# Loads and first units of a two-layer encoder trunk reordered: norm rows, weights, x, and two dense units together

## The chip, the cores and the metric

The kernel runs on one core of a Trainium2 chip. The metric is device microseconds of one execution; lower is better. It was timed in three runs, and one more execution was recorded by the hardware profiler. PE is TensorE (matmuls), PEld its weight load, DVE is VectorE, ACT is ScalarE, POOL is GpSimd and SP is SyncE, which here only issues DMAs.

## The reference

One inference step of an encoder trunk of two layers over 512 prompt frames and 32 sample frames (544 columns together), model width 1024, feed-forward width 2816. All is float32.

```python
def trunk(x, ssm0, conv0, gla0, hgrn0, p):
    h = x
    for l in range(DEPTH):                       # DEPTH = 2
        h = h + 0.5 * swiglu(rms_norm(h, p['norm_ffn1'][l]), p['ffn1_w_gu'][l], p['ffn1_w_down'][l])
        u = rms_norm(h, p['norm_mix'][l])
        if l % 2 == 0:
            m, s_ssm, s_conv, s_gla = mixer_ab(u, ssm0[j], conv0[j], gla0[j], p, j)
        else:
            m, s_h = mixer_c(u, hgrn0[j], p, j, lbs[j])
        h = h + m
        h = h + 0.5 * swiglu(rms_norm(h, p['norm_ffn2'][l]), p['ffn2_w_gu'][l], p['ffn2_w_down'][l])
    return rms_norm(h, p['norm_final']), ...     # and the new states

def rms_norm(x, w):
    return x * lax.rsqrt(jnp.mean(x * x, axis=-1, keepdims=True) + EPS) * w

def swiglu(x, w_gu, w_down):
    gate, up = jnp.split(x @ w_gu, 2, axis=-1)
    return (jax.nn.silu(gate) * up) @ w_down
```

The change touches the first few tens of microseconds: the load of x, its norm weights, and the first gate and up columns of the first feed-forward (l0f1). It also moves a little arithmetic on the lower bounds `lb` of the second layer's mixer.

## The kernel before

**Layout and units.** The activations lie transposed in SBUF, as 8 tiles of 128 channels by 544 columns: H (the residual stream), XH and XL (H times the norm weight, split into a high part in the matmul's reduced format and the remainder), and AH and AL likewise for the hidden layer. A dense product is cut into units. A unit is 128 output channels: 8 rows of weights (tiles of 128x128), each used in three products, high weight by XH, high weight by XL, low weight by XH, and each product in two halves of 272 columns. That is 48 matmuls for a unit with 8 rows, added up in one pair of banks of the PSUM tensor PD; unit u uses pair u % 2. The norm's own scale (one number per column, RS) is multiplied in only when the unit is read out, so PE need not wait for it.

**Engines.** For each unit SP loads a 512 KB block of weights into one of four `raw` slots. ACT copies it into `whi` (the high part, `hi`), DVE subtracts to get `wlo` (`lo`), and there are two buffers of each. PE runs the unit and increments `unit_done`; DVE evacuates it times RS (gate into TG, up into TU) and increments `pair_read`; ACT takes the silu, DVE multiplies, and ACT and DVE make AH and AL. Every engine runs its own list in program order, and semaphores order them against each other. `CREDIT = 4` is added to three of the semaphores at the start. Loops (`Fori`) cover repeated units.

**The head.** SP issues the sample rows of x, the four quarters of x (L287 to L289), five small row loads (L295), and then the weights (L300). ACT issues seven small row loads (L585), loads a function table, and waits. These rows are norm weights and the like, one row of 128 numbers per tile; PE turns 128 of them into columns (`vec`) in one transpose, L1980, behind a wait for all seven loads. POOL makes the identity matrix and, later, masks.

PE then turns x tile by tile (`turn_x`, L1983): four transposes for the prompt columns (L1990) and one matmul of 32 rows by a 32x32 identity for the sample (L1991). DVE copies each tile from PSUM into H (`take_x`), ACT makes XH (`first_x`, L593), DVE makes XL (L1247). Between these ACT takes the squares of x per token (`token_squares`, L602), for which all of x must have landed, and copies the first two weight blocks (`first_w`, L597). POOL makes the low parts of those two blocks (L467). PE interleaves: six tiles turned, row 0 of unit 0, tile 6, row 1, tile 7, the other rows of unit 0. Behind unit 0 comes `rms_columns` (L1998): four matmuls and one more with the per-token scales on a diagonal (DG, made by DVE) spread these over all partitions; ACT copies them to RS. Then two more transposes bring the late rows. Unit 1 and the rest of the first phase follow (L2018, L2019).

DVE and ACT also compute a small table LB (8 columns) right behind the late rows (L1254 to L1262, L632); its only reader is the second layer's mixer at 1753 us.

## Time and profile before

| | us |
|---|---|
| median of 3 runs | 2504.52 (2501.66 to 2510.34) |
| profiled execution, its own time | 2504.19 |
| span of its instructions | 2502.5 |
| PE busy | 2414.9 (96%) |
| DVE busy | 1278.8 (51%) |
| ACT busy | 979.0 (39%) |
| POOL busy | 17.9 (1%) |

The page's chain that ended last gives PE 81%, DVE 8%, ACT 4% of the span, and 68% of it is one line, L1899, the dense units. The mean granted clock is 0.988. The page also cuts the span into 40 slices: PE is at 7 tenths in the first and at 9 tenths in most others. A busy time counts every instruction's own duration, and matmuls overlap, so the distance between starts says more than the duration. "Idle before" with a releaser names what an engine waited for last.

### The profile page before, as it was taken

Reading aid. Unit: us, or ns where it says so; the run is one execution under the profiler, and the core shown is the slowest. Engines: PE = TensorE matmul, PEld = TensorE weight load, DVE = VectorE, ACT = ScalarE, POOL = GpSimd, SP = SyncE. Lnnn points to the kernel's source line nnn. Section 1 sums busy time; section 2 is a strip of 40 time slices with the busy share of each in tenths; the row PEclk is TensorE's granted clock in tenths of the full one; section 3 lists DMA queues with packets and bytes.
Section 4 is the critical chain, followed back from the end, with each engine's and each line's share of the span. In section 5 each row is a group of like instructions: output and inputs, shape, how many; then the busy total and the mean of one; then the engine's idle time right before and its main releaser. Section 6 shows DMA issues by size and latency. Waiting matters only on the chain.

```text
span 2502.5 us, 52737 instructions
## 1 busy us (share of the span) xinstructions
PE 2414.9 (96%) x21418; PEld 2384.1 (95%) x21418; DVE 1278.8 (51%) x1869; ACT 979.0 (39%) x1396; POOL 17.9 (1%) x52
## 2 busy tenths in 40 slices
PE   7999999888999999999999999999999988999998
PEld 7999999887899999999999999999999988999998
DVE  4442445778667564433444442444777755442443
ACT  4331223556345444321224331223677744331222
POOL 2000000000000000000000000000000000000000
PEclk9999999999999999999999999999999998999999
DMA  4232332322332222332232232232222222232331
GB/s 122 84 109 67 91 98 63 94 83 85 101 81 73 63 84 84 95 98 75 85 93 82 86 113 63 86 95 81 64 75 58 69 70 68 85 113 64 92 93 54
DMA packets 395809, 208.81 MB, mean 83 GB/s; under 512 B 9791, under 2 KB 391862, under 8 KB 395670
## 3 DMA queue, kind: packets, MB, share of 16 engines
q1 hardware_dynamic: 390094, 203.09, 28.3%
q10 hardware_dynamic: 5576, 3.77, 0.5%
q8 instruction: 98, 1.61, 0.3%
q14 instruction: 41, 0.34, 0.0%
HBM read 201.39 MB, written 5.45 MB: 83 GB/s over the span
## 4 chain that ended last, share of the span: by engine, by line
PE 81%; DVE 8%; ACT 4%; DVEq 3%; issue 2%; ACTq 2%; DMA 0%; POOL 0%; POOLq 0%
PE PD L1899 68%; PE PD L1926 8%; DVE wlo L1129 1%; DVE c_xl L1644 1%; DVE CV L1304 1%; DVEq L1645 1%; DVEq L1622 1%; DVE c_xl L1620 0%; ACT L482 0%; DVE c_bw L1605 0%; ACTq L888 0%; ACT whi L492 0%; PE PM L2250 0%; PE PM L2096 0%; ACT L639 0%
## 5 line engine op out<-in xcount | busy, mean ns | idle before, releaser
L492 ACT ACTIVATE whi<-raw 128x1024 fp32r<-128x1024 f32 (+4 forms) x348 | 381.6, 1097 | 1041.2 <-PE PD L1899 918.5
L1899 PE MATMUL PD<-XH,whi 128*128 128x272 f32 x3008 | 624.6, 289 | 3.0 <-ACT RS L527 1.5
L1899 PE MATMUL PD<-XL,whi 128*128 128x272 f32 x3008 | 621.8, 288 | 0.0
L1899 PE MATMUL PD<-XH,wlo 128*128 128x272 f32 x3008 | 620.4, 287 | 0.0
L1899 PEld LDWEIGHTS PD<-XH,whi 128*128 128x128 f32 x3008 | 472.4, 189 | 4.4 <-ACT RS L527 2.0
L1899 PEld LDWEIGHTS PD<-XL,whi 128*128 128x128 f32 x3008 | 473.7, 189 | 0.0
L1899 PEld LDWEIGHTS PD<-XH,wlo 128*128 128x128 f32 x3008 | 471.4, 189 | 0.0
L1899 PE MATMUL PD<-AH,whi 128*128 128x272 f32 x1408 | 290.5, 288 | 0.0
L1899 PE MATMUL PD<-AL,whi 128*128 128x272 f32 x1408 | 290.4, 288 | 0.0
L1899 PE MATMUL PD<-AH,wlo 128*128 128x272 f32 x1408 | 289.6, 287 | 0.0
L1141 DVE TENSOR_TENSOR wlo<-raw,whi 128x1024 fp32r<-128x1024 f32 (+2 forms) x172 | 222.6, 1294 | 104.7 <-ACT whi L492 102.9
L1129 DVE TENSOR_TENSOR wlo<-raw,whi 128x1024 fp32r<-128x1024 f32 (+4 forms) x176 | 220.0, 1250 | 63.5 <-ACT whi L492 51.8
L1926 PE MATMUL PD<-XH,whi 128*128 128x272 f32 x1040 | 226.2, 299 | 11.6 <-DVE wlo L1129 8.9
L1899 PEld LDWEIGHTS PD<-AH,wlo 128*128 128x128 f32 x1408 | 220.9, 188 | 0.0
L1899 PEld LDWEIGHTS PD<-AL,whi 128*128 128x128 f32 x1408 | 220.4, 188 | 0.0
L1899 PEld LDWEIGHTS PD<-AH,whi 128*128 128x128 f32 x1408 | 220.3, 188 | 0.1
L1926 PE MATMUL PD<-XH,wlo 128*128 128x272 f32 x1040 | 217.3, 291 | 0.0
L1926 PE MATMUL PD<-XL,whi 128*128 128x272 f32 x1040 | 216.9, 290 | 0.0
L1181 DVE SCALAR_TENSOR_TENSOR H<-PD,H 128x544 f32<-128x544 f32 x91 | 65.9, 725 | 291.2 <-PE PD L1899 284.6
L1204 DVE TENSOR_TENSOR TU<-PD,RS 128x544 f32<-128x544 f32 x88 | 63.8, 725 | 281.6 <-PE PD L1899 281.6
L1926 PEld LDWEIGHTS PD<-XH,whi 128*128 128x128 f32 x1040 | 165.7, 192 | 15.1 <-DVE wlo L1129 10.5
L1926 PEld LDWEIGHTS PD<-XL,whi 128*128 128x128 f32 x1040 | 165.7, 191 | 0.0
(413 smaller groups left out, 2449.6 us busy)
## 6 DMA issues: line engine op xcount, KB each, us to landing
raw<-in_ffn_w_gu SPq DMA_DIRECT2D x176, 512.0 KB, 3.8
raw<-in_ffn_w_down SPq DMA_DIRECT2D x32, 768.0 KB, 4.8
raw<-in_ab_w_in SPq DMA_DIRECT2D x44, 512.0 KB, 4.0
raw<-in_ffn_w_down SPq DMA_DIRECT2D x32, 640.0 KB, 4.4
raw<-in_c_w_in SPq DMA_DIRECT2D x32, 512.0 KB, 4.1
LM<-cum_rows SPq DMA_DIRECT2D x8, 512.0 KB, 4.8
raw<-in_ab_w_out SPq DMA_DIRECT2D x16, 256.0 KB, 2.8
raw<-in_ab_w_out SPq DMA_DIRECT2D x8, 512.0 KB, 4.0
```

Source lines behind the costliest of these rows:

```text
L492: A(whi[ps % 2][:, 0:k, :], raw[ps % 4][:, 0:k, :], ACT.Copy).then_inc(S["hi_ready"], 1)
L1129: TT(wlo[u % 2][:, 0:k, :], raw[u % 4][:, 0:k, :], whi[u % 2][:, 0:k, :].bitcast(F), ALU.subtract).then_inc(S["lo_ready"], 1)
L1141: TT(wlo[u % 2][:, 0:k, :], raw[u % 4][:, 0:k, :], whi[u % 2][:, 0:k, :].bitcast(F), ALU.subtract).then_inc(S["lo_ready"], 1)
L1181: STT(two(tile(H, m)), pair(ps), scale, two(tile(H, m)), ALU.mult, ALU.add)
L1204: TT(two(TU[:, :]), pair(ps), two(RS[:, :]), ALU.mult)
L1304: last = STT(cv[:, :], e[:, n:n + T + 3], vec[:, col:col + 1], cv[:, :], ALU.mult, ALU.add)
L1622: dve.drain().then_inc(S["tree_diff"], 1)
L1644: TT(xn[:, :, s, :], xn[:, :, s, :], yn[:, :, s, :], ALU.mult)
L1645: dve.drain().then_inc(S["tree_made"], 1)
L1899: last = mm(PD[:, 2 * (ps % 2) + s, 0:HT], wt[ps % 2][:, r, :], x[:, r, s * HT:(s + 1) * HT], start=(p == 0 and q == 0), stop=(p == 2 and ...
L1926: last = mm(PD[:, 2 * (ps % 2) + s, 0:HT], wt[ps % 2][:, r, :], x[:, r, s * HT:(s + 1) * HT], start=(p == 0 and r == 0), stop=(p == 2 and ...
```

## The change

1. SP: the first quarter of x goes first, then the sample rows, the second quarter, weights 0, the third and fourth quarter, weights 1. Then come eleven small row loads (six of them were ACT's), then weights 2 and 3.
2. ACT: the table load comes first; then one row load, `norm_ffn1` alone (16 rows). PE turns it with one matmul against a 16x16 identity. All other rows are turned in `rms_columns`, three transposes instead of two.
3. PE: before the first wait for rows it transposes the identity 12 times. DVE clears the unused partitions of the sample tile, and the sample's matmul takes all 128 rows.
4. PE: units 0 and 1 are run together, high rows as x arrives, low rows behind. `rms_columns` stands behind both, no longer between them.
5. DVE makes the low parts of the first weights (POOL did), and ACT prepares unit 2's high part ahead of RS. The first pass of ACT's and DVE's loops is written out without the step that is already done.
6. LB is computed in part behind l0f1 and in part at the start of l0f2.

```diff
+WARM = 12
         def _(sp):
-            sp.dma_start(xin[0:TS, NC, :], a["x_sample"].rearrange("b t d -> (b t) d")).then_inc(x_landed[4], 16)
-            for q in range(4):
-                sp.dma_start(xin[:, 0:NC, 2 * P * q:2 * P * q + 2 * P], xp[:, :, 2 * P * q:2 * P * q + 2 * P]).then_inc(x_landed[q], 16)
-            sp.wait_ge(S["consts_made"], 1)
-            for col, name, pat, n in [ ... five row loads ... ]:
+                part(0)
+                sp.dma_start(xin[0:TS, NC, :], a["x_sample"].rearrange("b t d -> (b t) d")).then_inc(x_landed[4], 16)
+                part(1)
+                weight(0)
+                part(2)
+                part(3)
+                weight(1)
+                sp.wait_ge(S["consts_made"], 1)
+                for col, name, pat, n in [ ... eleven row loads ... ]:
+                    sp.dma_start(rows[col % P:col % P + n, col // P, :], a[name].rearrange(pat, p=P)).then_inc(S["rows_late"], 16)
+                weight(2)
+                weight(3)
...
         def _(pool):
-            for u in range(2):
-                pool.wait_ge(S["hi_ready"], u + 1)
-                pool.tensor_tensor(wlo[u][:, 0:KT, :], raw[u][:, 0:KT, :], whi[u][:, 0:KT, :].bitcast(F),
-                                   ALU.subtract).then_inc(S["lo_ready"], 1)
...
         def _(act):
+            logs_set()
             act.wait_ge(S["consts_made"], 1)
+            act.dma_start(rows[0:16, 0, :], a["norm_ffn1"].rearrange("l (c p) -> (l c) p", p=P)).then_inc(S["first_rows"], 16)
             act.wait_ge(S["vec_psum"], 1)
-            A(vec[:, 0:P], PD[:, 2, 0:P], ACT.Copy)
+            A(vec[:, 0:16], PD[:, 2, 0:16], ACT.Copy)
...
-            for m in range(3):
-                first_x(m)
+            first_x(0)
+            first_x(1)
+            first_w(0)
+            first_x(2)
             for q in range(5):
                 act.wait_ge(x_landed[q], 16)
             token_squares(0)
             first_x(3)
-            first_w(0)
             token_squares(1)
             first_x(4)
+            first_w(1)
             token_squares(2)
             first_x(5)
             token_squares(3)
-            first_w(1)
+            first_x(6)
             token_squares(4)
-            first_x(6)
+            first_x(7)
             act.drain()
             A(RCOL[:, :], SSQ[:, :], ACT.Ln, scale=1.0 / D, bias=eps[:, 0:1])
-            first_x(7)
             act.drain()
             A(RCOL[:, :], RCOL[:, :], ACT.Exp, scale=-0.5).then_inc(S["rs_col"], 1)
+            hi(2, 0, KT)
             act.wait_ge(S["rs_psum"], 1)
...
         def _(dve):
+            dve.memset(xin[32:64, NC, :], 0.0)
+            dve.memset(xin[64:128, NC, :], 0.0)
+            dve.drain().then_inc(S["x_cleared"], 1)
             take_x(0)
...
+                if m == 5:
+                    lo(0)
+            lo(1)
             dve.wait_ge(S["rs_col"], 1)
...
+            lo(2)
+            dve.wait_ge(S["masks_made"], 1)
+            ffn("l0f1", 1, begun=True)
+
             dve.wait_ge(S["late_ready"], 1)
             TT(LB[:, 0, :], vec[:, V_LB:V_LB + KT], vec[:, V_LB:V_LB + KT], ALU.subtract).then_inc(S["lb_in"], 1)
...
         def _(pe):
             pe.wait_ge(S["consts_made"], 2)
-            pe.wait_ge(S["rows_landed"], 16 * 7)
-            pe.transpose(PD[:, 2, 0:P], rows[:, 0, :], ident[:, :]).then_inc(S["vec_psum"], 1)
-            pe.wait_ge(x_landed[4], 16)
+            for n in range(WARM):
+                pe.transpose(PD[:, 0, 0:P], ident[:, :], ident[:, :])
+            pe.wait_ge(S["first_rows"], 16)
+            mm(PD[:, 2, 0:16], rows[0:16, 0, :], ident[0:16, 0:16], start=True, stop=True).then_inc(S["vec_psum"], 1)
+            pe.wait_ge(S["x_cleared"], 1)
...
-                mm(PM[:, b + 1, 0:TS], xin[0:TS, NC, m * P:(m + 1) * P], ident[0:TS, 0:TS], start=True, stop=True).then_inc(S["x_psum"], 1)
+                mm(PM[:, b + 1, 0:TS], xin[:, NC, m * P:(m + 1) * P], ident[:, 0:TS], start=True, stop=True).then_inc(S["x_psum"], 1)
+            def high_rows(u, r):
+                if r == 0:
+                    pe.wait_ge(S["hi_ready"], u + 1)
+                pe.wait_ge(S["xh_ready"], r + 1)
+                pe.wait_ge(S["xl_ready"], r + 1)
+                for p, x in enumerate((XH, XL)):
+                    for s in range(2):
+                        mm(PD[:, 2 * u + s, 0:HT], whi[u][:, r, :], x[:, r, s * HT:(s + 1) * HT], start=(p == 0 and r == 0), stop=False)
+            def low_rows(u, r0, r1):
+                if r0 == 0:
+                    pe.wait_ge(S["lo_ready"], u + 1 + CREDIT)
+                for r in range(r0, r1):
+                    for s in range(2):
+                        last = mm(PD[:, 2 * u + s, 0:HT], wlo[u][:, r, :], XH[:, r, s * HT:(s + 1) * HT], start=False, stop=(r == KT - 1))
...
-            for m in range(6):
+            for m in range(5):
                 turn_x(m)
-            first_row(0)
+            high_rows(0, 0)
+            turn_x(5)
+            high_rows(0, 1)
+            high_rows(0, 2)
             turn_x(6)
-            first_row(1)
+            high_rows(0, 3)
             turn_x(7)
-            for r in range(2, KT):
-                first_row(r)
+            for r in range(4):
+                high_rows(1, r)
+            for r in range(4, 6):
+                high_rows(0, r)
+                high_rows(1, r)
+            low_rows(0, 0, 6)
+            for r in range(6, KT):
+                high_rows(0, r)
+                high_rows(1, r)
+            low_rows(0, 6, KT)
+            low_rows(1, 0, KT)
             rms_columns()
-            unit(1, 0, KT, XH, XL)
             run_rest("l0f1_up0", XH, XL)
```

## Rows read from the trace of the kernel before

**Rows 1.** Chain of waits, first 60 us: start, length (us), what

```profile
4.40 6.01 DMA rows<-in_ssm_norm_w
...
10.54 0.45 PE PD L1980
10.99 0.85 PE PM L1990 x4
...
12.41 1.04 PE PM L1990 x4
13.45 0.58 PE PM L1991 x2
...
20.13 2.60 POOL wlo L467
...
29.16 6.12 PE PD L1926 x36
35.28 0.89 PE PM L2002 x8
36.17 0.33 PE PM L2003 x2
...
36.88 23.17 PE PD L1899 x185
```

**Rows 2.** Table by windows: length, PE, PEld, DVE, ACT, POOL busy, clock, DMA share, GB/s

```profile
10.00:20.00 10.00, 9.46 (x36) 7.18 (x37) 6.10 (x9) 5.22 (x8) 1.41 (x6) 1.00 0.75 184
```

**Rows 3.** The line that loads x, and the issue of the sample rows (KB, us to landing)

```profile
L289 SPq DMA_DIRECT2D xin<-in_x_prompt x4: 424/508/512, 1.3 to 2.9; - x4
...
DMA to landing us min/median/max: 3.9/5.6/7.2
...
xin<-in_x_sample SPq DMA_DIRECT2D x1, 128.0 KB, 2.3
```

**Rows 4.** Timeline, first 60 us: start, length (us), engine, line, operation

```profile
14.99 0.79 DVE L1247 SCALAR_TENSOR_TENSOR XL<-H,vec,XH 128x544 fp32r<-128x544 f32 x1
...
30.62 0.66 PE L1926 MATMUL PD<-XH,whi 128*128 128x272 f32 x2
...
31.07 0.65 PE L1926 MATMUL PD<-XL,whi 128*128 128x272 f32 x2
```

**Rows 5.** Chain of waits, from 425 to 500 us

```profile
483.29 0.85 PE PM L2060 x4
```

**Rows 6.** Table by windows of 2 us, around two waits of PE

```profile
476.00:478.00 2.00, 0.00 (x0) 0.00 (x0) 1.73 (x8) 0.14 (x1) 0.00 (x0) 0.50 0.00 0
...
896.00:898.00 2.00, 1.00 (x8) 1.00 (x9) 1.90 (x4) 0.66 (x1) 0.00 (x0) 1.00 0.84 254
```

**Rows 7.** Groups of the first 45 us: busy us, mean ns | idle before

```profile
L1247 DVE SCALAR_TENSOR_TENSOR XL<-H,vec,XH 128x544 fp32r<-128x544 f32 x8 | 8.0, 1011 | 1.5 <-ACT XH L593 0.7
...
L593 ACT ACTIVATE XH<-H,vec 128x544 fp32r<-128x544 f32 x8 | 5.9, 742 | 5.4 <-DVEq L1239 5.4
L1238 DVE COPY H<-PM 128x544 f32<-128x544 f32 x8 | 5.8, 724 | 16.4 <-PE PM L1991 16.4
L602 ACT ACTIVATE SQX<-xin 128x1024 f32<-128x1024 f32 (+1 forms) x5 | 5.3, 1058 | 0.4
...
L597 ACT ACTIVATE whi<-raw 128x1024 fp32r<-128x1024 f32 x2 | 2.1, 1042 | 0.0
...
L1251 DVE TENSOR_SCALAR DG<-ident,RCOL 128x128 f32<-128x128 f32 x5 | 1.1, 283 | 0.0
...
L602 ACT ACTIVATION_READ_ACCUMULATOR SQX<-xin 128x1 f32 (+1 forms) x5 | 0.9, 188 | 0.0
...
L626 ACT ACTIVATE RS<-PM 128x544 f32<-128x544 f32 x1 | 0.6, 626 | 5.5 <-PE PM L2003 5.5
```

**Rows 8.** Timeline of DVE at the start of l0f2's units 2 and 1

```profile
952.76 1.23 DVE L1141 TENSOR_TENSOR wlo<-raw,whi 128x1024 fp32r<-128x1024 f32 x1 [1.47 <-ACT whi L492]
954.92 0.72 DVE L1204 TENSOR_TENSOR TU<-PD,RS 128x544 f32<-128x544 f32 x1 [0.93 <-PE PD L1899]
```

More of the change, by code:

```diff
@@ L313, in ffn @@
+            def ffn(tag, gu, down, start=0):
                 gu = gu.rearrange("(k p) n -> p k n", p=P)
                 for g, (f0, nf) in enumerate(GROUPS):
-                    columns(f"{tag}_up{g}", lambda b, i: gu[:, :, ds(i * (2 * P) + ((b % 2) * FF + (f0 + b // 2) * P), P)])
+                    columns(f"{tag}_up{g}", start=0 if g else start, view=lambda b, i: gu[:, :, ds(i * (2 * P) + ((b % 2) * FF + (f0 + b // 2) * P), P)])
                     dn = down[f0 * P:(f0 + nf) * P, :].rearrange("(k p) n -> p k n", p=P)
@@ L541, in up @@
                             A(tile(AH, 2 * i + b // 2), AV[:, :], ACT.Copy).then_inc(S["ah_ready"], 1)
-                    run(f"{tag}_up{g}", up)
+                    run(f"{tag}_up{g}", up, tag == "l0f1" and g == 0)
                     hidden[0] += nf
@@ L1113, in _ @@
             rms(2)
+            act.wait_ge(S["lb_in"], 1)
+            A(LB[:, 1, :], LB[:, 0, :], ACT.Exp).then_inc(S["lb_exp"], 1)
             ffn("l0f2", 3)
@@ L1212, in body @@
                                 up(None, u0 + b, b)
-                                lo_ahead(u0, 2 * t + b, i, k, last)
+                                if t or b or not skip:
+                                    lo_ahead(u0, 2 * t + b, i, k, last)
                             hold("dve", S["silu_done"], 2 * i + (base + t + 1))
@@ L2003, in rms_columns @@
                 mm(PM[:, 1, 0:TS], ones[0:TS, :], DG[0:TS, NC, 0:TS], start=True, stop=True).then_inc(S["rs_psum"], 1)
-                pe.wait_ge(S["rows_late"], 16 * 5)
-                for n in range(2):
-                    last = pe.transpose(PM[:, 2, n * P:(n + 1) * P], rows[:, n + 1, :], ident[:, :])
+                pe.wait_ge(S["rows_late"], 16 * 11)
+                for n in range(3):
+                    last = pe.transpose(PM[:, 2, n * P:(n + 1) * P], rows[:, n, :], ident[:, :])
                 last.then_inc(S["vec_late"], 1)
-            for m in range(6):
+            for m in range(5):
                 turn_x(m)
-            first_row(0)
+            high_rows(0, 0)
+            turn_x(5)
+            high_rows(0, 1)
+            high_rows(0, 2)
             turn_x(6)
-            first_row(1)
+            high_rows(0, 3)
             turn_x(7)
-            for r in range(2, KT):
-                first_row(r)
+            for r in range(4):
[9 more added lines that the diff above has]
+            low_rows(1, 0, KT)
             rms_columns()
-            unit(1, 0, KT, XH, XL)
             run_rest("l0f1_up0", XH, XL)
```

85 lines of the change are left out of this document (46 added, 39 removed).

## The prediction

> **What bounds the kernel now.** The page comes first: PE is busy for 96% of the span, and from 36.88 us on the chain of waits is one line of PE's dense matmuls, 185 in 23.17 us, 0.125 us each [rows 1]. Whatever lets this stream begin earlier moves everything behind it. The chain of the first 60 us shows what it waits for: 6.01 us for the last of seven small row loads, which lands at 10.41; then, for each tile of x, four transposes and a 32-row matmul of the sample rows; then 2.60 us for POOL's low part of the first weights; then unit 0, the norm columns, unit 1 [rows 1]. The table by windows shows PE 9.46 us busy of 10 between 10 and 20, and this is transposes only [rows 2]. So the end is set at the head, by landing, by ACT and DVE feeding PE, and by PE's own pace.
>
> The mark I compare is the start of unit 2 (third block of 48 matmuls). Before: unit 1 starts at 36.88 and takes 48 x 0.125 = 6.0, so the mark is 42.9 [rows 1].
>
> **First loads.** The x quarters are issued from 1.3 to 2.9 and land 3.9 to 7.2 us later: the first at 5.2, the last at 10.1, one per (10.1 - 5.2) / 3 = 1.6 us [rows 3]. After, x0 and the sample rows go first (same bytes, 5.2), and a 512 KB weight block stands between x1 and x2: x1 6.8, first weights 8.4, x2 10.0, x3 11.6, second weights 13.2. The eleven small loads and weights 2 and 3 stand behind on SP; weights 2 are wanted past 27, so 4 us of issuing there is covered.
>
> PE now waits for one row load instead of seven. Before it in ACT's queue stands the moved table load (1.28 us); I put its issue at 2.0. The landing is not shown for such a load alone. Bounds: 2.3 us, as the sample rows took on an idle queue [rows 3], and 6.01, the last of seven [rows 1]; so 4.3 to 8.0. I take 5.3, nearer the single load, as six of the seven are gone from its queue. What the trace shows is 6.01 us for 4 KB, with x under way. The Trainium skill ("DMA: Bandwidth & Descriptors", Queues, rings and completion order) says each DMA engine takes turns between queues packet by packet; by that rule a lone small load needs one turn, near my 5.3, and if instead it stood behind the x issued ahead of it, it would land with x1 at 6.8 and the gain would be 1.5 less. The trace does not decide.
>
> The 12 warm-up transposes start at 2.4 (identity made) and take 12 x 0.21 = 2.6 at the pace of the first four of x, 0.85 for four [rows 1], so until 5.0, under the wait for the rows: nothing, or up to 0.7 if the rows land at 4.3. DVE's two clears of 1024 columns are at most 1.23 each, as a low part of that width [rows 8]; over by 3.5: hidden. The row multiply takes 0.45 as L1980 did [rows 1]: transposes of x start at 5.8, not 10.99: 5.2 gained at this point.
>
> **Transposes.** Each tile took 1.04 + 0.58 us on the chain [rows 1]. The four are 0.85; the sample rows' matmul is now 128 rows deep, and the switch to a 32-row form goes. Price between 0.1 (two tiny multiplies) and the old 0.56: I take 0.2, so 1.05 a tile.
>
> **ACT and DVE feed.** Copy 0.72, XH 0.74, XL 0.79, square 1.06 + 0.19, whi 1.04, wlo on DVE 1.23 [rows 4, 7, 8]. With small gaps between them: tile 0 is copied by 7.8, XH0 by 8.65, whi0 (weights there at 8.4) 9.4 to 10.45, XH2 by 11.2. Then ACT waits for x3 at 11.6: 0.4 us lost to the weight block put before it. From 11.6 come five squares (6.2), XH3 to XH7 (3.7) and whi1 (1.04): whi1 is ready at 16.6, XH5 at 18.6, XH6 at 20.6, XH7 at 22.6, XL7 at 23.5. DVE: lo(0) behind XL5, 19.5 to 20.8; lo(1) 23.5 to 24.8; five DG columns 1.1: 25.9. POOL's two low parts, of which one stood on the chain with 2.60, are gone [rows 1].
>
> **PE.** Tiles 0 to 3 follow DVE's copies; turn 4 at 10.35 (x2 there at 10.0, copy 2 done), to 11.4. From here PE has work without a break: row 0 of unit 0 (four matmuls, 0.9 at 0.226 each, the pace at 30.6 to 31.1 [rows 4]) 12.3; turn 5 13.35; rows 1 and 2 15.15; turn 6 16.2; row 3 17.1; turn 7 18.15. Behind stand 80 matmuls of both units.
>
> Their pace is the largest unknown. The profile's clock column says 1.00 for these first windows, but two matmuls take 0.45 there and 0.25 later: that is the 1.2 GHz level, and it rose at about 32.0 (the 36 matmuls from 29.16 took 6.12: with n at 0.226 and the rest at 0.125 and a hop of 0.3, n is some 13), 2.9 us into the first stretch of matmuls alone [rows 1, 4]. Four transposes take 0.85 us here and 0.85 at 483.29, behind a window with a granted clock of 0.50 [rows 1, 5, 6]. Ten us of nearly unbroken transposes had not raised it [rows 2]. So I take the rise 2.9 us after 18.15, at 21.05: 13 matmuls at 0.226, 67 at 0.125 = 8.4, end 29.45. Against the warm-up the Trainium skill speaks too ("TensorE: Matmul & The Clock Gate", Part 4, PE-mode transpose): full clock does not engage for transposes. By this rule and by the row the 12 transposes buy nothing.
>
> Do the inputs come in time? low(0) is wanted at 23.4 (there 20.8), row 7 after 24.9 (there 23.5), low(1) at 27.45 (there 24.8), DG at 29.45 (there 25.9). All have 1.4 us or more: PE bounds, ACT's chain is second.
>
> Then the norm columns, 0.89 + 0.33 [rows 1]: 30.7. Here a **new wait** opens. Before, unit 1 stood behind the columns and covered the evacuation; now unit 2 needs unit 0's bank, so PE waits for RS (0.63) and for TG (0.72, as the copy), with hops: 32.3 [rows 7]. Less 0.2 to 0.4 for three row transposes within it. Queued behind PE's wait is only its dense stream; unit 3's weights come by about 35, under unit 2. hi(2) starts when unit 0 ends at 27.45 and lo(2) is done by 29.8: late for nothing. PE's idle of 1.3 us should not lower the clock: at 896 to 898, with 1.00 us idle, it reads 1.00; it reads 0.50 where PE was empty for the whole window, 476 to 478 [rows 6].
>
> **Moved small work.** The LB arithmetic (8 columns wide, one ACT exponential and four DVE operations) leaves the head and goes to the start of l0f2, behind RS. The next low part there ends at 952.76 + 1.23 = 954.0, and the end of the unit that hides it is taken up at 954.92 [rows 8]. ACT's exponential, at most the 0.63 of the 544-wide RS copy, shifts the first to 954.6; DVE's operations fall into its 1.47 idle before that low part [rows 8], and take it up only if they cost over 0.37 each. Cost nothing; 0.5 if that cover of 0.9 is gone. One 8-column subtraction behind l0f1: 0 to 0.3.
>
> **Sum.** Mark 42.9 to 32.3: 10.6 us. By parts: rows 5.2; the rest, 5.4, is POOL's 2.6, the shorter tiles, and PE's gaps at the low level filled by unit 1, less 1.6 for the new wait. The profiled execution's own time is 2504.19 (span 2502.5 and 1.7 around it), less 10.6 = 2493.6. The median of the runs shown is 0.3 above the profiled one, so I forecast 2493.8.
>
> **Rivals.**
> (B) Late start: the rows land at 8.0 instead of 5.3, or a quarter of x comes later than 1.6 per block. All of PE's chain moves by 2.7: gain 7.9, 2496.6. For it: 6.01 us measured for a row load; against: that one had six ahead. 0.12.
> (C) The high level comes early, during warm-up or the mixed rows. Then PE is through earlier and ACT bounds: lo(1) 24.8, low rows 16 x 0.125, 26.8, columns 28.0, wait 1.6: mark 29.6, gain 13.3, 2491.2. Against: 9.46 us of transposes did not lift it [rows 2]. For: here matmuls are mixed in without the idle of 0.3 in each tile. 0.13.
> (D) It does not do what it says: unit 0 and 1 together find inputs late (POOL's mask work beside DVE slows XL, as XL averages 1.01 against 0.79 [rows 4, 7]), ACT's chain slips by 5 to 6 and only half the gain is left: 2499. XL must lose over 1.4 in total to bound at all. 0.08.
> (E) Slower: the level stays at 1.2 GHz. Place: the dense stream from 18.15. PE idles for 1.3 to 1.6 at RS just after two units, and if the clock falls there or never rose, each matmul costs 0.226 - 0.125 = 0.10 more. It eats the gain of 10.6 after 106 extra slow matmuls, so it decides only if the rise comes later than about 24 us after where I have it; at a rise 40 us late the time is 2511. For: at 483.29 the low level stood on some us after PE's idle [rows 5, 6]; against: matmuls alone lifted it within 2.9 us [rows 1, 4]. 0.03.
>
> **How the numbers follow.** Forecast 0.64, B 0.12, C 0.13, D 0.08, E 0.03. The forecast's own range: start 4.8 to 6.5, rise 1.5 us either way (0.75), tile price up to 0.36 more for the three tiles in the full stretch: 2492 to 2496. To leave out no more than 2 in 10, also for a median of few runs (2501.7 to 2510.3 before): 2490.5 to 2498. A measurement of this kernel tells 0.3% (7.5 us) from no change; the border is 2497.0. Forecast and C are under it, save 0.05 for the measurement, B mostly: faster 0.83. D and the rest of B: same 0.14. E: slower 0.03.
>
> **What would show it.** In the profile after: first transposes of x at about 5.8 (5.2 and 6.5 are within); x3 landing near 11.6; four transposes and the sample matmul in 1.05; matmul pairs at 0.45 until about 21 and 0.25 after; no POOL wlo; an idle of PE of 1.3 to 1.6 before unit 2, put down to DVE or ACT RS, at about 31; unit 2 at 32.3; from there equal blocks of 6.0, and the start of l0f2's second unit earlier by the same 10.6. Wrong would be a first transpose after 7, a wait for XH or lo before the columns, or a difference that shrinks later than 60 us.

## The result, and the profile after

The changed kernel takes 2499.57 us (median of 14 runs, 2495.6 to 2502.73), the kernel before, run beside it, 2504.77 (14 runs, 2501.66 to 2510.61): a ratio of 0.9976, 95% interval 0.9968 to 0.9983. That is 5.2 us, 0.24%, faster; 10.6 was forecast, and the time lies above the top of the range (2498.0). The profiled execution took 2499.31, with a span of 2497.6, against 2504.19 and 2502.5 of before.

The chain of waits of the kernel after, first 60 us (start, length, what):

```profile
4.17 8.41 DMA xin<-in_x_prompt
...
12.82 1.06 ACT SQX L620
...
16.49 0.96 ACT whi L615
...
17.49 4.29 PE PD L2035 x32
21.78 1.51 PE PD L2043 x12
23.29 2.01 PE PD L2035 x16
25.30 2.52 PE PD L2043 x20
27.82 0.89 PE PM L2051 x8
28.72 0.35 PE PM L2052 x2
...
29.09 0.63 ACT RS L646
...
29.80 0.72 DVE TG L1221
...
30.72 29.30 PE PD L1929 x232
```

The row load and POOL's low part have gone from the chain of [rows 1]; in their place stand the fourth quarter of x, ACT, and then the matmuls of both units without a gap. The last three rows are the new wait: columns done at 29.06, unit 2 at 30.72. Its counterpart before is 48 matmuls behind the start of unit 1. In the traces this block of 48 takes 5.78 (before's stream of 3168 matmuls takes 396.06 from 36.88, after's of 3120 takes 390.28), so before's mark is 42.66, and the profiled pair gains 11.9 at the mark.

TensorE in the timeline of the kernel after, up to 15 us (start, length, engine, line, operation):

```profile
2.34 2.82 PE L2010 MATMUL PD<-ident 128*128 128x128 f32 x12 [2.34 <-POOLq L453]
5.09 0.60 PE L2012 MATMUL PD<-ident,rows 16*128 16x16 f32 x2
5.63 1.11 PE L2024 MATMUL PM<-ident,xin 128*128 128x128 f32 x4
...
6.82 1.09 PE L2024 MATMUL PM<-ident,xin 128*128 128x128 f32 x4
...
12.89 0.65 PE L2035 MATMUL PD<-XL,whi 128*128 128x272 f32 x2
...
14.64 0.41 PE L2035 MATMUL PD<-XL,whi 128*128 128x272 f32 x2
```

x is being transposed from 5.63 (before: 10.99 [rows 1]), one tile per 1.17 us. A pair of matmuls reads 0.65 at 12.89 and 0.41 at 14.64 (lengths overlap: one per 0.226 and 0.125, as in [rows 4]), so the pace rose between them, at about 14.0 by the transposes in between, long before the 21.05 of the forecast. Other executions of the changed kernel have it up earlier still, behind transposes alone. In after_fill (experiment 5), whose head is that of after, the first four transposes of x take 0.66 instead of 1.11, and in head_after (experiment 2) those of tile 4 and the very first dense matmuls are fast:

```profile
5.62 0.66 PE L2024 MATMUL PM<-ident,xin 128*128 128x128 f32 x4
```

```profile
10.99 0.66 PE L2031 MATMUL PM<-ident,xin 128*128 128x128 f32 x4 [0.45 <-DMA xin<-in_x_prompt]
...
11.63 0.50 PE L2042 MATMUL PD<-XH,whi 128*128 128x272 f32 x2
```

So in the profiled pair the head brought more than was promised, and more than half of it is missing at the end. The experiments look for where.

### The profile page after: what moved, and what is told of

It reads as the page before. It is cut to its first block, busy times and chain, and to the rows that moved or that the text cites. A ratio compares the mean times of both kernels' runs of the same rounds, so it can differ in the third digit from the quotient of the medians.

```text
span 2497.6 us, 52702 instructions
## 1 busy us (share of the span) xinstructions
PE 2416.8 (97%) x21432; PEld 2388.3 (96%) x21432; DVE 1280.7 (51%) x1873; ACT 966.2 (39%) x1387; POOL 13.7 (1%) x50
## 4 chain that ended last, share of the span: by engine, by line
PE 81%; DVE 8%; ACT 4%; DVEq 3%; issue 2%; ACTq 2%; DMA 0%; SPq 0%
PE PD L1929 68%; PE PD L1956 8%; DVE wlo L1149 1%; DVE CV L1326 1%; DVE c_xl L1666 1%; DVEq L1667 1%; DVEq L1644 1%; DVE c_xl L1642 0%; ACT L502 0%; PE PM L2301 0%; DVE c_bw L1627 0%; ACTq L906 0%; ACT whi L512 0%; PE PM L2310 0%; ACT L657 0%
## 5 line engine op out<-in xcount | busy, mean ns | idle before, releaser
L1956 PE MATMUL PD<-XH,whi 128*128 128x272 f32 x1024 | 222.0, 298 | 10.8 <-DVE wlo L1149 10.6
```

Of the source, the lines that this page charges most:

```text
L1956: last = mm(PD[:, 2 * (ps % 2) + s, 0:HT], wt[ps % 2][:, r, :], x[:, r, s * HT:(s + 1) * HT], start=(p == 0 and r == 0), stop=(p == 2 and ...
```

## The experiments

### 1. The same two kernels again, and how far one execution speaks for a kernel

No edit: copy_before and copy_after ran on one chip, after_again on another.

> The kernel before again, nothing edited. Low stretches were at 475, 499, 520, 622, 663, 1868, 2029 and 2073 us, none at 896. If the places are fixed by the program, they come again within 1 us. If they depend on where PE's waits fall against something that runs freely, some come and go, each worth about 1.7 us where PE is dense, and the span moves by as much.

> The changed kernel again, nothing edited. In the profiles at hand unit 2 starts 11.9 us earlier than before (42.65 to 30.72), but the end is only 4.9 earlier. Theory L (given back later): unit 2 starts at 30.5 to 31 here too, and the rest of the loss lies behind 433 us, in stretches of low granted clock and in waits of the later stages. Theory H (the head varies): in most executions unit 2 starts late, at 34 to 37, and the one profile at hand is a lucky one. L also asks whether the low stretches stand at the same places as in the profile at hand (464, 488, 509, 611, 652, 887, 1765, 2021, 2065 us) or move from execution to execution.

> The changed kernel once more, unaltered, on the chip of the runs beside it. All theories: about 2499.5, between 2497 and 2501. It is the yardstick for the two candidates, which so far were compared only through the kernel before.

Measured: before 2504.91 (8 runs) under the name copy_before, after 2499.88 (8 runs; ratio 0.9972, 0.9958 to 0.9986) and 2498.89 (11 runs; 0.9971, 0.9959 to 0.9982). So the gain over the whole is 5.0 to 6.6 by medians. Theory L is borne out in copy_after (unit 2 at 30.60), and H is not.

Their traces can be cut at matmuls that both kernels have: the mark, the start of the stream of 3168 behind layer 0's mixing, the start of the stream of 2760 behind layer 1's mixing, and the end. The table also holds the edited whole kernels described below; each number is a difference of two starts in a chain of waits (after_nowarm's trace lacks two matmuls at the second cut, so 0.2 may be on the wrong side of it).

```
profiled        mark   mark to   3168 to   2760 to   clock      clock
execution       at     3168      2760      end       2000-2060  2060-2095
before          42.66  906.09    1146.48   407.27    0.97       0.76
before_pad      40.13  906.77    1146.45   407.25    0.97       0.76
copy_before     39.77  906.88    1149.29   407.26    0.94       0.71
after           30.72  909.49    1149.76   407.63    0.94       0.71
copy_after      30.60  909.90    1149.77   407.63    0.94       0.71
after_again     32.30  911.32    1149.01   407.67    0.94       0.71
after_nowarm    30.68  909.31    1149.88   407.63    0.94       0.71
after_delay     44.06  909.21    1148.85   407.68    0.94       0.75
nowarm_fill     30.97  910.83    1147.78   407.62    0.97       0.76
after_fill      31.23  908.78    1145.76   407.63    1.00       0.76
```

For the profiled pair: 11.94 gained at the mark, 3.40 lost in layer 0, 3.28 lost up to layer 1's last stretch, 0.36 in the tail; left 4.9, the difference of the spans. Three things are to be seen. Before's own mark differs by 2.9 between executions. The second column separates the kernels: 906.1 to 906.9 before, 908.8 to 911.3 after. The third does not separate the kernels; it goes mostly with the last two columns (experiment 7). The low stretches stand at the same places in before and copy_before up to 670 us (some 2 us earlier in the latter, as its head is), but in layer 1 some come and go: before has one at 1868 to 1872, copy_before one at 1770 to 1776 instead.

### 2. The head alone

All four kernels stop after layer 0's first FFN and store one tile of H there, so the rest is left out and only the head and one dense stream remain (short_... and head_... are the same cut, on two chips):

```
             ffn("l0f1", 0, 1)
+            return
```

> The kernel before, ended behind the first feed-forward (l0f1, about 434 us); one tile of H is stored, everything later is left out. With short_after it times the head alone. Expected 438 to 442 us.

> The changed kernel, ended at the same place. Theory L: 11.5 to 12.2 us below short_before in the median of all executions. Theory H: 5 to 8 below. My forecast's head (mark at 32.3) would be 10.6.

> Before, stopped after layer 0's first FFN (as short_before; the rest is left out, so its output is not the reference's). Theory W (before's head comes in two kinds, by the moment at which the granted clock rises: 36 columns of L1926 in 4.71 us and the stream's start at 34.0 to 34.4, seen in the profiles of copy_before, mid_before and before_pad; or 6.05 to 6.12 us and the start at 36.7 to 36.9, seen in before and short_before): single times spread over 2.7 us or more, from about 429.5 to 432.5, and the profiled one agrees with its kind. Theory S (the head of before is one kind, 36.7, and the others were exceptions): 432.3 within 1.

> The changed kernel, stopped at the same place (the rest left out, so its output is not the reference's). Both theories: 420.1 within 0.6, stream's start at 30.3 to 30.8, since its clock rises while only transposes and the small terms run; what differs between the theories is only what is subtracted from: the gain of the head is 9.4 or 12.3 by W, by the kind of before, and 12.3 always by S.

Measured: 432.68 and 432.09 before, 420.12 and 420.71 after. All nine runs of each together: medians 432.26 (430.28 to 433.58) and 420.61 (419.56 to 421.07), so the head gains 11.65. (short_before was expected at 438 to 442, which was too high; the difference of the short pair, 12.56, lies just above the 12.2 of theory L and far from H's 8.) It is the head of before that spreads. The last matmuls of unit 0 with their pace, and the start of unit 1, in the chain of waits of copy_before:

```profile
27.69 4.71 PE PD L1926 x36
...
33.99 397.17 PE PD L1899 x3168
```

and of head_before:

```profile
4.80 5.85 DMA rows<-in_ssm_norm_w
...
29.14 4.71 PE PD L1933 x36
...
35.45 391.17 PE PD L1906 x3120
```

The same 36 matmuls took 6.12 in the execution that I forecast from [rows 1]. There the pace rose at 32.1; in copy_before it rose near 27, in head_before near 28.6. The rows' landing moves too, from 9.49 in copy_before to 10.65 here and 10.41 in [rows 1]. Of six profiled heads of before (one of them before_pad's), stream starts were 33.99, 34.07, 34.35, 35.45, 36.74 and 36.88: the one that I took was the latest. By marks the gain is 9.2 or 12, by the execution one compares with. Neither theory of head_before holds as it was put: single times spread over 2.4 us, where W asked for 2.7 or more and S for 1 either way, and the pace rose early as in W's first kind, but the start at 35.45 lies between W's two.

### 3. Pieces of the head

Without the 12 warm-up transposes (short_nowarm, cut as above, and after_nowarm, whole):

```
-WARM = 12
+WARM = 0
```

> short_after without the 12 transposes of the identity. My forecast held that they buy nothing: within 0.3 us of short_after (420.1), and the matmul pairs still turn from 0.45 to 0.25 at the same place. The rival: with them PE is busy from 2.3 on and the level rises at 14 because of it; then without them it rises later (17 to 21) and the end is 1 to 2 us later.

> The changed kernel without the 12 transposes. In the short form it cost 0.6 us. Theory P: the code of the heads moves back to nearly its old place, the stops are 2 or 3 as before, and the whole is 0.5 us faster than the changed kernel at most, 2499.0 to 2500.0. Theory Q: 4 stops stay, 0.6 slower.

Measured: 420.71 (4 runs) against 420.61, and 2495.22 (5 runs; ratio 0.9959, 0.9946 to 0.9972). In the timeline of short_nowarm the pace rises between these rows:

```profile
15.04 0.66 PE L2042 MATMUL PD<-XH,whi 128*128 128x272 f32 x2
15.54 0.41 PE L2042 MATMUL PD<-XL,whi 128*128 128x272 f32 x2
```

That is some 1.3 us later than in short_after, and unit 2 starts at 31.22 instead of 30.33. But the moment of the rise moves by more than that from execution to execution: in after_nowarm and nowarm_fill (experiment 5), which have no such transposes either, the pace is up by 11.1 and 10.2. In the times of the cut kernels it shows as 0.1, which is no difference. The intervals of the whole kernels overlap (0.9972 is in both), and nowarm_fill below, also without them, came out at 0.9975: the 4 us of after_nowarm cannot be put down to the transposes. Neither of its theories came out: it has four stops, as Q said, but is not slower. after_nowarm and after_fill, the two that looked 4 us faster, ran on one chip, on which the changed kernel itself was not timed.

The sample rows turned in their old form, 32 rows deep, instead of 128 (short_row32, cut as above):

```
-mm(PM[:, b + 1, 0:TS], xin[:, NC, m*P:(m+1)*P], ident[:, 0:TS], ...)
+mm(PM[:, b + 1, 0:TS], xin[0:TS, NC, m*P:(m+1)*P], ident[0:TS, 0:TS], ...)
```

> short_after with the sample rows' matmul over 32 rows again (32x32 identity). My term: 0.2 us instead of 0.56 per tile, on the path for three or four tiles, so 1.0 to 1.5 us later, all in the timeline before 18. If the gaps of 0.33 also keep the 1.2 GHz level, another 1 to 3 us.

Measured: 424.13 (4 runs), 3.5 above the 420.61; in the profiles unit 2 starts at 34.00 instead of 30.33. Its timeline of TensorE:

```profile
5.63 1.11 PE L2031 MATMUL PM<-ident,xin 128*128 128x128 f32 x4
6.67 0.63 PE L2032 MATMUL PM<-ident,xin 32*128 32x32 f32 x2
7.23 1.11 PE L2031 MATMUL PM<-ident,xin 128*128 128x128 f32 x4
```

A tile takes 1.60 at the low pace, against 1.17. That is not the whole of it, and 0.43 times eight tiles, though near 3.5, is not how it comes about. Along the two chains of waits the first dense matmul starts 1.64 later behind five tiles, and the other three cost 0.29, 0.33 and 0.19 more, together 2.45. The other 1.2 is pace: in this execution it rises only at about 18.5, and the same eight matmuls behind tile 5 take, here and then in short_after:

```profile
16.35 2.11 PE PD L2042 x8
```

```profile
14.28 1.09 PE PD L2042 x8
```

So the expectation's second half came true as well (the gaps also keep the low level, another 1 to 3 us), though in one profile. The count of all heads points the same way: with the 32-row form (six of before and this one) no transpose is fast ahead of the first dense matmul, and with the padded form they are in eight of thirteen. This line alone is worth nearly a third of the head's gain; the forecast had priced it at 0.36 a tile, and only for three.

### 4. Up to the end of layer 0

mid_before, mid_after, mid_again (the latter two are one kernel) stop after layer 0's second FFN; layer 1 is left out:

```
             ffn("l0f2", 3)
+            return
```

> The kernel before, ended behind l0f2 (the second feed-forward of layer 0, about 1346 us); one tile of H is stored, all of layer 1 is left out. With mid_after it says how much of the 12.6 us of the head is left there, as a median over executions and not from one trace. In the two pairs of traces the lead fell from 11.9 to 8.5 and from 9.2 to 6.1 up to this point.

> The changed kernel, ended at the same place. If the give-back of both pairs is systematic: 9 to 9.5 us below mid_before (1.3 in the GLA heads, 1.6 to 1.9 in a low clock behind the wait at 886). If only chance set the low clock behind that wait, about 11. If nothing is systematic up to here, 12.6.

> mid_after once more, unaltered (stops at the end of layer 0's second FFN, layer 1 left out), beside mid_fill on the same chip. All theories: 1333.0, within 0.6.

Measured: 1342.45 (5 runs, four of them within 0.8) before, 1333.07 and 1333.10 after (10 runs together: 1332.4 to 1339.7). With the head's 11.65 that gives a ladder of medians: 11.65 at the end of the first FFN, 9.4 where layer 0 ends, 5.0 to 6.6 at the end of the program. What is lost between the first two steps stands in the chains of waits. Before, from 600 to 960 us:

```profile
763.47 0.50 issue
802.25 0.46 issue
...
897.00 50.84 PE PD L1899 x406
```

After, the same stretch:

```profile
722.93 0.52 issue
752.66 0.65 issue
762.73 0.41 issue
792.21 0.45 issue
...
886.54 52.76 PE PD L1929 x406
```

"issue" is time in which TensorE waits for nothing that the profile shows. These stops stand among the many tiny matmuls of the mixing heads; before has two (0.96 us), after four (2.03): 1.07 of the 3.40. The other row is the same 406 matmuls behind the wait for GOL, in 52.76 instead of 50.84: 1.92. What is left of the 3.40 is 0.4. Stops this short vary: copy_before has two (0.94), but mid_before three (1.31).

The 1.92 are a fall of the granted clock, in the table by windows of the kernel after:

```profile
886.00:888.00 2.00, 1.46 (x11) 1.46 (x12) 2.00 (x4) 0.36 (x1) 0.00 (x0) 0.99 0.73 213
888.00:890.00 2.00, 2.00 (x11) 2.00 (x10) 0.91 (x2) 0.00 (x0) 0.00 (x0) 0.50 0.00 0
890.00:892.00 2.00, 2.00 (x13) 2.00 (x12) 0.72 (x1) 1.13 (x2) 0.00 (x0) 0.66 0.00 0
```

TensorE had stood still for 1.86 us, from 884.68 to 886.54. Before has the same wait (895.14 to 897.00, its end is in the second window of [rows 6]), and behind it the clock reads 1.00 in this window and in the next:

```profile
898.00:900.00 2.00, 2.00 (x19) 2.00 (x18) 1.37 (x3) 0.00 (x0) 0.00 (x0) 1.00 0.02 5
```

I had taken this wait as evidence that such an idle is harmless. The fall stands behind it in six of the seven profiled executions of kernels with the change that still have the wait (all but after_delay), and in none of four without the change. The falls stand behind waits that end between 886.4 and 890.3, and none behind waits that end between 894.6 and 901.6. In these eleven traces, then, what the wait costs goes with the moment at which it comes, and the change moved the moment; that after_delay, the same instructions 15 us later, is without the fall speaks for the moment and against the kernel. What makes one moment differ from another is not shown.

A third term is missing in the profiled pair, but not in others. From the mark to the stream of 144 matmuls ahead of the mixing heads (696.58 before, 685.28 after) the clock stands at half for 27.1 to 27.3 us in all, summed over the table by windows, in the four executions without the change and in six of the ten with it (in after_delay without what its own delay brought, see experiment 6), but for 30.6 to 34.1 in the other four (after_again, mid_after, mid_fill, nowarm_fill). The same window of after and of nowarm_fill:

```profile
658.00:662.00 4.00, 4.00 (x34) 4.00 (x33) 2.11 (x3) 0.63 (x1) 0.00 (x0) 1.00 0.22 66
```

```profile
658.00:662.00 4.00, 4.00 (x19) 4.00 (x19) 1.56 (x3) 0.99 (x2) 0.00 (x0) 0.50 0.00 0
```

Half of the surplus is lost, up to 3.4 us. It is the larger part of why nowarm_fill, with its wait filled (experiment 5) and only three stops (1.36), still has 910.83 in the second column of the table: 4.7 more than before. The stream of the first FFN adds a term of its own, in both kernels: it takes 1.11 longer in copy_before, copy_after and after_fill (397.17 for 3168 matmuls where before takes 396.06). With the stops, the fall behind GOL, half of that surplus and this stretch, each entry of the second column comes out within 0.8.

### 5. Matmuls in the wait

The wait for GOL is filled with 14 matmuls whose result is thrown away: in mid_fill (stops as mid_again), in after_fill (whole), and in nowarm_fill (whole, with WARM = 0):

```
+if p == 1 and r == 4:
+    for n in range(14):
+        mm(PM[:, 3, 0:HT], whi[...][:, 0, :], GOH[:, 0, 0:HT],
+           start=True, stop=True)
 wait_parts(p, r)
```

> The changed kernel stopped at the end of layer 0's second FFN, as mid_after (its output is not the reference's, layer 1 and the last stores are left out), with the 14 discarded matmuls in the wait for GOL. Theory C: 1.7 to 2.0 below mid_again, so about 1331.2, which brings the lead over mid_before (1342.45) from 9.4 to about 11.3; granted clock 1.00 behind the wait. Theory N (no loss at this place: the time is lost elsewhere and the fall only coincides): the same as mid_again within 0.4, about 1333.0.

> The changed kernel with 14 matmuls into a free bank in PE's 1.86 us wait at 886 us, the output unused. In three traces of the changed kernel the granted clock fell to 0.50 at 888 to 890 for 3.4 us, in three of before it did not. Theory C (the wait lets the clock fall when it falls wholly between two of the moments at which the level may change, which differ from execution to execution): with the wait filled it never falls there; the trace reads 1.00 from 886 to 892, and the median gains 0.8 to 1.7. If it falls nonetheless, the wait is not the cause.

> The changed kernel without its 12 warming transposes and with the 14 discarded matmuls in TensorE's wait for GOL in layer 0 (as in after_fill). Theory C (the fall of the granted clock behind that wait costs about 1.9 us): at least 1.5 us below after_again, so 2498 or less, and granted clock 1.00 in all stretches of the 8 us behind the wait. Theory V (the differences of after_nowarm and after_fill to the changed kernel were only differences of the chips, or of where the clock falls in layer 1): within 1 us of after_again. If both edits are worth what they seemed, 4 each and independent, about 2491.5; I hold 2495 for likeliest, since the warming transposes can be worth at most their 0.6 in the head.

The timeline, the chain of waits and the table by windows of mid_fill show what they do in the trace:

```profile
884.91 1.93 PE L2428 MATMUL PM<-GOH,whi 128*128 128x272 f32 x14
...
886.93 51.04 PE PD L1939 x406
...
888.00:890.00 2.00, 2.00 (x18) 2.00 (x17) 1.30 (x4) 0.00 (x0) 0.00 (x0) 1.00 0.08 25
```

The wait is full, the clock stays at 1.00, and the 406 matmuls take 51.04 instead of 52.76. Against mid_again, this execution starts behind the wait 0.29 later (886.93 against 886.64) and the next stream 1.43 earlier (938.89 against 940.32): 1.72 gained at this place. But the times do not bear a gain out, and theory C fails on them: mid_fill 1335.38 (5 runs, 1333.2 to 1338.25) against 1333.10 (1332.4 to 1339.7) on the same chip, when 1331.2 was expected; nowarm_fill 2498.22 against after_again's 2498.89, their ratios 0.9975 and 0.9971; only after_fill, 2495.76 (5 runs, 0.9962, 0.9950 to 0.9975), looked faster, and it was not timed beside the changed kernel. nowarm_fill was to be at 2498 or less, and 1.5 below after_again; it is 0.7 below. In the trace of mid_fill the clock falls once more elsewhere (at 448 to 452), where mid_again's does not. In all three traces with the wait filled the 406 matmuls take 50.84 to 51.04. So the fall is the cause of the 1.9 in the profiled pair, which is shown by taking it away; that it is the cause of the 2.3 in the medians is not shown. No version beat the changed kernel beyond the measurement.

### 6. Place in the code, and place in time

12 transposes of the identity ahead of TensorE's first wait in before, which change nothing else (before_pad):

```
+for n in range(12):
+    pe.transpose(PD[:, 0, 0:P], ident[:, :], ident[:, :])
 pe.wait_ge(S["rows_landed"], 16 * 7)
```

> The kernel before with 12 transposes of the identity put into PE's program ahead of its wait for the rows, where PE is idle until 10.5 anyway. Nothing else moves. Three traces of before show 2 or 3 stops of PE put down to issue in the GLA heads (763, 802 us; 1.0 us in all), three of the changed kernel show 4 (723, 753, 763, 792; 2.0). Theory P (the place of PE's later code in its instruction stream makes them): this one shows other stops than before and the stage from 700 to 870 takes 0.5 to 1.5 us longer, with the same head. Theory Q (they come from data and timing): 2 stops as before, time as before.

Measured: 2505.33 (12 runs, ratio 0.9999, 0.9989 to 1.0008): no change in the whole. But in its chain of waits the stops in the mixing heads are four, as in the kernel after, where before has two:

```profile
732.00 0.27 issue
761.43 0.49 issue
771.39 0.41 issue
```

and one at 800.81 (0.45), 1.62 us together. The stretch of the heads, 700 to 870, is 0.4 longer than in before and 0.8 than in copy_before, where theory P said 0.5 to 1.5. That fits stops tied to a place in TensorE's stream of instructions, not to what the engines do there, but one trace with four beside three without the edit, with two, two and three, does not show it. And place is not the whole rule: after_nowarm, with these twelve taken out of the kernel after, still has four; nowarm_fill, with the same instructions up to here as after_nowarm, has three; and after_delay, with the same instructions for TensorE as after, has three here and one at 600.85. Nor do they all go one way: in layer 1 before has stops of 0.81 and 0.61 at 1855 and 1994, copy_before one of 0.80 at 1854, after one of 0.62 at 1883. And padded before keeps its layer 0 stretch (906.77), as it has no fall behind GOL.

Then the changed kernel with unit 2 delayed by 20 clears of 544 columns on DVE ahead of the first evacuation (0.51 each, 0.73 with the drain; after_delay). It asks whether the lost time belongs to something tied to absolute time:

```
+for n in range(20):
+    dve.memset(SQ[:, :], 0.0)
+    dve.drain()
 ffn("l0f1", 1, begun=True)
```

> The changed kernel with 20 clears of a scratch tile on DVE (0.5 to 0.6 us each, with a drain) ahead of the first evacuation, so that unit 2 starts about 11 to 12 us later, where the kernel before had it; PE's program is the same. Theory P and chance: all of the delay reaches the end, about 2511. Theory R (something later is tied to absolute time, so that a lead at the head is given back): the end is only 5 to 6 us later, as before, 2505.

Measured: 2512.18 (9 runs, ratio 1.0028, 1.0018 to 1.0038), 12.6 above after (timed on another chip), where unit 2 starts 13.3 later (44.06 against 30.72). The delay comes through almost whole, and theory R's 2505 does not come. So nothing in the program waits for a fixed moment; that excludes one kind of cause for the missing 5 to 7 us. The trace shows one thing more. TensorE's idle in the delay is followed by a clock of 0.50 from 44 to 50, and the stream of 3120 matmuls takes 393.05 instead of 390.28. Without these 2.77, which the delay itself brought, the entry in the second column of the table is 906.4: the changed kernel, started late, takes as long for layer 0 as before does (906.1 to 906.9). As far as one trace can show it, the loss there is thus not work that the change added.

### 7. Layer 1, from the runs at hand

The table by windows of before, then of copy_before, around layer 1's mixing:

```profile
2000.00:2060.00 60.00, 53.59 (x606) 51.55 (x605) 36.63 (x65) 26.50 (x49) 0.00 (x0) 0.97 0.22 64
2060.00:2095.00 35.00, 24.76 (x153) 23.15 (x151) 19.63 (x26) 14.20 (x20) 0.00 (x0) 0.76 0.17 50
```

```profile
2000.00:2060.00 60.00, 53.34 (x597) 51.35 (x596) 36.14 (x65) 26.02 (x48) 0.00 (x0) 0.94 0.21 63
2060.00:2095.00 35.00, 25.25 (x150) 23.75 (x149) 19.62 (x26) 14.18 (x20) 0.00 (x0) 0.71 0.17 50
```

and of after:

```profile
2000.00:2060.00 60.00, 54.51 (x606) 52.70 (x605) 32.22 (x59) 24.04 (x42) 0.00 (x0) 0.94 0.25 73
2060.00:2095.00 35.00, 25.24 (x146) 23.58 (x146) 19.72 (x26) 17.12 (x22) 0.00 (x0) 0.71 0.16 45
```

A mean of 0.97 over 60 us is 60 x 0.03 / 0.5 = 3.6 us at half the clock, 0.94 is 7.2; 0.76 and 0.71 over 35 us are 17 and 20. With 0.97 and 0.76 this part takes 1146.5 (before, before_pad) or 1147.8 (nowarm_fill), with 1.00 and 0.76 1145.8, with 0.94 and 0.71 1149.0 to 1149.9, whether the kernel is changed (four) or not (copy_before); after_delay, with 0.94 and 0.75, 1148.85. So the 3.3 us lost here in the profiled pair go, for most of them, with the granted clock in the waits of the mixing, and an execution of before can lose them as well: copy_before takes 2.8 longer than before, with no edit between them. The clock is not all of it, as the same two readings stand beside 1146.5 and 1147.8. That it is the cause is argued from these readings; no run here takes the falls away in layer 1. That executions with the change do so more often (five of seven have 0.94 and 0.71 or 0.75, against one of three) would explain why the medians lose some 3 to 4 us here (from 9.4 to between 5.0 and 6.6); with so few profiles this stays open, and why they should is not known.

## Why the prediction was wrong

**The step that failed is the last one: that all of the mark's gain is kept to the end** ("from there equal blocks of 6.0, and the start of l0f2's second unit earlier by the same 10.6"). The blocks of the dense stream are equal (396.05 for 3168 matmuls in both kernels), but the 8.54 left at that very stream (948.75 against 940.21) is already 3.4 short of the mark's 11.9, and 4.9 is left at the end. By medians the gain is 11.65 behind the head, 9.4 behind layer 0, and 5.0 to 6.6 at the end. What stood between in the profiled pair is not work that the change added. It is 1.07 of stops among tiny matmuls, 1.92 of granted clock behind one wait in layer 0, and 3.3 in layer 1, for the most part with the granted clock. The forecast had priced the clock at one place only, at the new wait in the head, where nothing happened, and so put the whole loss at nothing, without a reason. Its own sign of being wrong, a difference that shrinks later than 60 us, is what came. Why the falls and stops come more often with the change stays open. I had one row in hand that showed how near it was: at 896 to 898 the idle was harmless in the execution that I read [rows 6].

**Its second fault is that one execution stood for the kernel.** The sum started from before's latest head of six. Its mark, 42.9, was right for that head (42.66), but four of the other five start 1.4 to 2.9 us earlier. The range held the uncertainty of the head (2492 to 2496), and some 2 us on either side for the spread of few runs; it held nothing for what follows the head. Rival D has nearly the time that came (2499), but for a reason that did not occur: XL took 0.785 on average, and in the profiled execution no input of the dense stretch was late by more than 0.2. (In head_after, where the pace was up sooner, TensorE waited 0.78 for XL and 0.54 for whi, and unit 2 still started at 30.62.)

Of the steps in the head:

- **Rows' landing: right.** Forecast 5.3, done at 5.0 (first use at 5.09), first transpose of x at 5.63 against 5.8. Two small errors cancel in it: the load was issued at 1.33, not 2.0, and took 3.7 us, not 3.3, with x under way. The forecast's reading of the Trainium skill ("DMA: Bandwidth & Descriptors", Queues, rings and completion order), that each DMA engine takes turns between queues packet by packet, is not contradicted by the landing at 5.0. But this trace does not test it, as only the first quarter of x was issued ahead of the load (at 0.81, landed no sooner than 4.9), and the second behind it, at 1.87.
- **Tile price: undersized by 0.12.** 1.17 against 1.05; the row form that it replaces, 1.60 here, undersized more (experiment 3).
- **x3: 1.2 late.** ACT's square waited for it until 12.82, forecast 11.6. The four issues of x took up to 2.17 us each on SP, against 0.51 before [rows 3], so x3 was issued from 4.17 on instead of 2.9; why they took longer is not shown. Turn 4 waited 0.56 for x2.
- **The pace: wrong by 7 us, and rival C's place.** In the profiled execution it rose at about 14.0, while transposes and the first matmuls alternated. C's event came; its mark of 29.6, moved by the 1.2 that x3 was late, is 30.8, against 30.72. The reason that the forecast gave is wrong too. It took from before's head that transposes do not lift the pace, and of the six heads of before this is so: it rose 4.9 us behind the first dense matmul in copy_before (22.04), 5.4 in head_before (23.21), 9 in before (22.98). But in eight of the fourteen heads of kernels with the change it was up before any dense matmul, in after_fill from 5.6 on, behind the 12 transposes of the identity and one small matmul; in after_fill, after_again and after_delay it fell once more and rose again. The Trainium skill ("TensorE: Matmul & The Clock Gate", Part 4, PE-mode transpose) says that full clock does not engage for transposes. These traces differ, four transposes in 0.66 us where others take 1.11, and the measurement decides.
- **What bounds: the other one.** In the profiled execution, with the pace up early, ACT was the limit until 17.49 (0.18 of waiting for whi1 alone, but the chain runs through ACT's squares and whi1 from 12.82); from there 80 matmuls at 0.129. The columns started at 27.82, forecast 29.45.
- **The new wait: right.** From 29.06 to 30.72, 1.66, forecast 1.6; TensorE idle for 1.19, forecast 1.3, and no fall of the clock behind it.
- **The mark: 30.72 against 32.3.** Two faults against each other, x3 later by 1.2 and the pace up sooner, left 1.6 in the kernel's favour.
- **Warm-up worth nothing: right in size, by luck.** It is within 0.1 in the cut kernels, but not because transposes leave the pace alone: in four of the eleven heads with the 12 transposes the pace is up within the first tile of x, and in none of the three without. Nothing came of it, as x's later quarters and ACT set when unit 2 starts (30.3 to 32.3 with them, 30.7 to 31.2 without, short_row32 and after_delay aside).
- **LB's move free: not contradicted.** No stop of its kind stands in the chain of l0f2.

## What to carry to other kernels

A gain at the head of a long kernel is a gain at that point: walk it through the trace, and at every wait of TensorE of one to two microseconds and every stream of tiny matmuls allow for some of it to be given back, here 3 in layer 0 and 3 in layer 1 of 12. A property read from one kernel's head (here, that transposes leave the pace low) may not hold once the instructions between them change. Before a sum starts from one profiled execution, take a second one of the same kernel; a single term that moves by 3 us between them, as the head of before did, is a quarter of such a gain. A single trace in which a wait left the clock alone does not show that it always will.

## What the runs showed of the hardware

- The same idle of 1.86 us on TensorE is followed by a granted clock of 1.00 in one execution and 0.50 in another (before 898 to 900, after 888 to 890), at 1.9 us for the stream behind it; of eleven traces with this wait, six have the fall. Filling it with matmuls keeps 1.00, but the median did not follow.
- Stops of 0.2 to 1.0 us stand in TensorE's stream of tiny matmuls, where it waits for nothing that the profile shows. Their number differs between executions of the same instructions (four in after, three in after_delay). With 12 instructions more at the start of the program one trace of before has four of them, where three traces without have two, two and three, and the time of the whole did not move.
- A transpose-like matmul of 32 rows between ones of 128 costs 0.43 us more per tile than one of 128 rows padded with zeros (1.60 against 1.17 a tile at the low pace), in spite of its smaller size, and 0.19 at the high pace (0.77 against 0.58).
- The pace of TensorE in a cold head can rise 9 us behind the first dense matmul or, in another order of instructions, before it: four 128x128 transposes took 1.11 or 0.66 us in executions of one and the same head.
